# A two-layer network on one core: where the LoRA, decay, key and output-turning steps stand in the written order of an attention/RWKV stage

### What does this kernel compute?

```
xn = rms_norm(h); proj = xn @ w_in            # 1024 -> 7464 columns
y_a = attention(q, k, v) over the 64 best keys of an index score
y_b = sc_b * causal_conv(sc_c * sc_u)
y_c = rwkv7_time_mix(rw_z, ...)
h   = h + (sum_g sigmoid(gate_g) * (y_g @ w_branch_g)) @ w_out
h   = h + ffn(rms_norm(h))
```

```
zw    = w0 + tanh(lw) @ w_up                  # "lora", first half
decay = exp(-exp(-0.5) * sigmoid(zw))
a     = sigmoid(a0 + la @ a_up)               # "lora", second half
kk    = k * k_k;  kk = kk * rsqrt(max(sum_head(kk*kk), 1e-24))
kf    = k * (1 + (a - 1) * k_a)
scan over time of state, with -kk, kk*a, kf, v, decay and r
```

### What was edited?

`lora(0)` goes from the middle of unit uc2 to behind `kk_root` after uc1; `decay(0)` goes ahead of uc2's round, pv and turn, where it stood behind `kk_scale`; `keys(0)` goes ahead of uc3's round, pv and turn, where it stood behind them; `post(0)` and `post(1)` go from behind `tok(1)` after ga1 to behind `mask(1)` after cb1. No arithmetic is changed.

```diff
-    rwkv = [[], [("kk", 0)], [("lora_inputs", 0), ("kk_square", 0)], [("kk_sum", 0), ("kk_root", 0)], [("kk_inverse", 0)], [], []]
+    rwkv = [[], [("kk", 0)], [("lora_inputs", 0), ("kk_square", 0)], [("kk_sum", 0), ("kk_root", 0), ("lora", 0)],
+            [("kk_inverse", 0), ("decay", 0)], [("keys", 0)], []]
     for n, unit in enumerate(hosts):
         put(unit, *([("conv", n - 2)] if 2 <= n < 6 else []), *rwkv[n])
         put(unit, ROUND_NEXT, *[(name, n - lag) for name, lag in (("pv", 3), ("turn", 2), ("scores", 0)) if 0 <= n - lag < 4])
-    amid(("uc", 2), ("lora", 0))
-    put(("uc", 2), ("kk_spread", 0), ("kk_scale", 0), ("decay", 0))
-    put(("uc", 3), ("keys", 0))
-    put(("cb", 1), ("chunk", 0), ("mask", 0), ("chunk", 1), ("mask", 1))
+    put(("uc", 2), ("kk_spread", 0), ("kk_scale", 0))
+    put(("cb", 1), ("chunk", 0), ("mask", 0), ("chunk", 1), ("mask", 1), ("post", 0), ("post", 1))
...
-    put(("ga", 1), ("invert", 0), ("tok", 1), ("post", 0), ("post", 1))
+    put(("ga", 1), ("invert", 0), ("tok", 1))
```

### Where does the old version spend its time?

How to read it: one execution, slowest core, us unless ns; L and a number is a source line. 1 busy time by engine, 2 the same in 40 slices (tenths; PEclk the granted TensorE clock), 3 DMA queues, 4 the chain that set the end, 5 groups by cost and what they waited for, 6 DMA issues and landing times.

```text
span 1773.9 us, 31039 instructions
## 1 busy us (share of the span) xinstructions
PE 1722.0 (97%) x13152; PEld 1564.3 (88%) x13152; DVE 1131.5 (64%) x1601; ACT 930.5 (52%) x1368; POOL 164.7 (9%) x196
## 2 busy tenths in 40 slices
PE   6999999899999999999899999999999999999998
PEld 5988999899998988998899998888788988887887
DVE  5878455677666967455676766656765656567654
ACT  5483424455445573425354445665775456656742
POOL 0353500000000444400000000000000000000000
PEclk8999999999998999999899999999999999999998
DMA  5442433345544433523455454434335454343451
GB/s 202 167 143 98 136 122 119 141 172 186 190 167 144 160 119 108 173 100 116 145 191 192 169 189 166 166 119 166 119 143 209 147 191 150 134 166 119 156 197 52
DMA packets 48058, 268.36 MB, mean 151 GB/s; under 512 B 13552, under 2 KB 14448, under 8 KB 16176
## 3 DMA queue, kind: packets, MB, share of 16 engines
q1 hardware_dynamic: 38448, 264.80, 41.9%
q10 hardware_dynamic: 8704, 0.53, 0.3%
q0 software_dynamic: 768, 1.05, 0.2%
HBM read 264.52 MB, written 1.84 MB: 150 GB/s over the span
## 4 chain that ended last, share of the span: by engine, by line
PE 78%; DVE 14%; ACT 6%; issue 2%; POOL 1%; DMA 0%; SPq 0%; DVEq 0%; ACTq 0%
PE bank L1323 13%; PE bank L1324 13%; PE bank L1325 13%; PE bank L2337 8%; PE bank L2339 8%; PE bank L2338 8%; DVE w_low L861 4%; ACT arena L1982 1%; ACT arena L609 1%; PE bank L1435 1%; PE bank L1511 1%; PE bank L1512 1%; PE bank L2408 1%; PE bank L1513 1%; ACT w_high L546 1%
## 5 line engine op out<-in xcount | busy, mean ns | idle before, releaser
L861 DVE TENSOR_TENSOR w_low<-slab,w_high 128x2048 fp32r<-128x2048 f32 x250 | 577.3, 2312 | 250.2 <-ACT w_high L546 249.4
L1323 PE MATMUL bank<-act_high,w_high 128*128 128x256 f32 x2304 | 663.7, 288 | 8.8 <-DVE act_low L927 4.9
L1324 PE MATMUL bank<-act_low,w_high 128*128 128x256 f32 x2304 | 655.2, 284 | 0.0
L1325 PE MATMUL bank<-act_high,w_low 128*128 128x256 f32 x2304 | 655.0, 284 | 0.0
L546 ACT ACTIVATE w_high<-slab 128x2048 fp32r<-128x2048 f32 x250 | 474.2, 1898 | 162.8 <-PE bank L2339 80.3
L1323 PEld LDWEIGHTS bank<-act_high,w_high 128*128 128x128 f32 x2304 | 443.5, 192 | 19.3 <-issue 11.6
L1324 PEld LDWEIGHTS bank<-act_low,w_high 128*128 128x128 f32 x2304 | 443.8, 193 | 0.6 <-issue 0.5
L1325 PEld LDWEIGHTS bank<-act_high,w_low 128*128 128x128 f32 x2304 | 443.5, 192 | 0.0
L2337 PE MATMUL bank<-w_high,act_high 128*128 128x512 f32 x768 | 306.5, 399 | 0.0
L2339 PE MATMUL bank<-w_low,act_high 128*128 128x512 f32 x768 | 301.1, 392 | 0.0
L2338 PE MATMUL bank<-w_high,act_low 128*128 128x512 f32 x768 | 300.8, 392 | 0.0
(11 more groups left out here) (233 smaller groups left out, 1627.9 us busy)
## 6 DMA issues: line engine op xcount, KB each, us to landing
slab<-stream_a SPq DMA_DIRECT2D x144, 1024.0 KB, 4.8
slab<-stream_b SPq DMA_DIRECT2D x104, 1024.0 KB, 4.8
residual<-x_t SPq DMA_DIRECT2D x4, 256.0 KB, 4.0
lora_weights<-lora SPq DMA_DIRECT2D x2, 512.0 KB, 7.5
out_t<-residual SPq DMA_DIRECT2D x4, 256.0 KB, 2.2
d_inverse<-arena POOLq DMA_DIRECT2D x2, 256.0 KB, 3.8
constants<-common SPq DMA_DIRECT2D x1, 390.0 KB, 6.4
constants_a<-const_a SPq DMA_DIRECT2D x1, 368.0 KB, 9.1
```

What stands on the lines that cost most here:

```text
L861: line.did(line.eng.tensor_tensor(core.wl[u % PARTS][:, 0:SLAB_WIDTH[u]], core.slab[u % SLABS][:, 0:SLAB_WIDTH[u]], core.wh[u % PARTS][:, ...
L1323: eng.matmul(out, wh, xh, start=first, stop=False, skip_group_check=True)
L1324: eng.matmul(out, wh, xl, start=False, stop=False, skip_group_check=True)
L1325: return eng.matmul(out, wl, xh, start=False, stop=last, skip_group_check=True)
```

### What were the times without the change?

| what | value |
|---|---|
| median of 3 runs | 1777.03 us |
| profiled execution | 1775.76 us, span 1773.9 us |
| TensorE matmul busy | 1722.0 us, 97% of the span |
| TensorE weight load busy | 1564.3 us, 88% |
| VectorE busy | 1131.5 us, 64% |
| ScalarE busy | 930.5 us, 52% |
| GpSimd busy | 164.7 us, 9% |
| mean granted TensorE clock | 0.981 |
| HBM | 150 GB/s over the span |

### Faster or slower?

Run time went up by 2.2%.

The changed kernel takes 1815.8 us (median of 4 runs, 1814.61 to 1818.33) against 1776.39 us for the kernel before it on the same chip (4 runs, 1775.17 to 1778.94). The ratio is 1.0222, with a 95% interval of 1.0204 to 1.024: slower, by 39.4 us. The forecast was 1808 with a range of 1797 to 1820. The direction held; the size is 8 us above the forecast, a little beyond the third rival (1814).

The account below looks back on a forecast made before the run. TensorE, busy in 97% of the span, was taken as the bound. Stages a1 (+15.4) and a0 (+13.8) plus 2.2 for the clock gave +31.4 us on 1775.76 profiled, 1807.2; the median, 1.27 higher, gave 1808, range 1797 to 1820.

Parts of the forecast that it names:

- third rival: TensorE's clock stays low more often behind waits of 2.6, 8.7 and 2.4 us: 5.8 over the forecast, 1814; 17%.
- What bounds the kernel: TensorE, busy in 97% of the span; its waits and slow clock in both "a" stages hold 12.5 us to win.
- Lora ahead of pv(0), turn(1), scores(3): After kk_sum: 0.6 us idle in lora, then turn(1) waits 2.6 for lora's last sigmoid; +3.0 us a stage.
- Decay ahead of round and turn(2): After uc2: kk_spread waits 8.7 us for turn(2)'s first copy to free bank 6; +7.2 us a stage.
- Keys(0) ahead of pv(2): After uc3: pv(3) waits about 5 us for VectorE's pv(2) to free bank 7; +5.2 us a stage.
- Post behind mask(1): After cb1: post(0) waits 2.4 us, waits before keys(1) and chunk(2) go; net 0 in a1, -1.6 in a0.
- The sum: Stage a1 +15.4 us, a0 +13.8, together 29.2; with 2.2 for the clock, +31.4 in total.
- the clock in the sum: 2.2 us behind turn(1)'s waits, both stages; 1.5 kept behind the 8.7 us wait, at most 1.0 more a stage.
- VectorE held by GpSimd: GpSimd's convolution of uc2 may delay VectorE's scan and subtraction: 0 to +1.4 us a stage, taken as 0.
- fourth rival: GpSimd holds VectorE's scan behind uc2: +1.4 to +2.9 us, 1810; 12%.
- The first: Faster: turn(2)'s first copy leaves bank 6 by the reciprocal, so up to 12.5 us are won, 1764; 3%.
- The second: VectorE reaches pv(2) in time, so the 5.2 us a stage for keys(0) goes: 1798; 8%.

Follow-up runs that it names:

- spread_other_banks: The changed kernel with kk_spread writing banks 3 and 4 in place of 6 and 7, every engine's order kept; 1799.27 us, ratio 1.0132 to the kernel before.
- keys_only: The kernel before with only keys(0) moved, ahead of uc3's round, pv(2) and turn(3); 1792.06 us, ratio 1.0091.
- warm_all: The changed kernel with unused fp32 matmuls at three waits: 4 before turn(1), 20 before kk_spread, 12 before pv(3); 1812.26 us against the changed kernel's 1815.46.
- spread_amid_tok_first: The kernel before with kk_spread and kk_scale between the halves of uc3, and tok(0) ahead of keys(1); 1771.29 us against 1777.88, ratio 0.9963.
- post_only: The kernel before with only post(0) and post(1) moved, behind mask(1) after cb1; 1789.52 us, ratio 1.0072.
- warm: The changed kernel with 18 unused fp32 matmuls just before kk_spread's wait; 1813.01 us, ratio 1.0207 to the kernel before.
- decay_only: The kernel before with only decay(0) moved, ahead of the round and turn(2) after uc2; 1799.64 us, ratio 1.0133.

### Why was the prediction right in its mechanism and short in its size?

*What bounds the kernel.* Held. What was lost shows on TensorE, as idle time, slow clock and lora's stall. The 12.5 us that the change could win leave out the 0.30 before chunk(2), which the prediction names later: 13.1 in both stages.

*Lora ahead of pv(0), turn(1), scores(3): +3.0, and 1.1 for the clock.* Held: from the end of kk_sum (where lora begins now) to the end of uc2 the changed kernel takes 679.25 - 662.59 = 16.66 us where it took 652.94 - 640.50 = 12.44, +4.2. The wait was 2.13 for 2.6 forecast. Lora was 1.1 longer for 0.6; the trace shows 0.46 of that as the weight load's wait for the clamp, and the rest isn't traced. Slow clock behind turn(1)'s wait is the remaining 1.3.

*Decay ahead of round and turn(2): +7.2.* Held: 690.43 - 679.25 = 11.2 us from uc2's end to kk_spread (10.8 forecast) against 3.6. The chain is the one walked, and `spread_other_banks` shows it by taking the bank out of it. The 0.4 over is VectorE held by GpSimd (below).

*Keys(0) ahead of pv(2): +5.2. Missed on the low side by 2.5.* From kk_spread to pv(3) it is 715.05 - 690.43 = 24.62 us where it was 16.93: +7.7. The wait is 5.51 for "about 5", and `keys_only` has the same. What was mis-sized is the 9.2 us from kk_spread's start to the end of uc3, taken over "slow clock included, as after any of these waits": they are 11.26 us (11.66 in a0, 158.46 - 146.80), 2.0 of the 2.5. kk_spread itself was slow as well, which it was not behind 1.49 us, and the slow stretch behind it lasted longer.

*Post behind mask(1): 0 in a1. Missed by 1.7.* The wait was forecast at 2.4 us and measured at 1.01, but a slow clock in cb1 had been called hidden by it, "up to 2.4 us of it". pv(3) and cb1 took 725.43 - 715.05 = 10.4 us instead of 7.2: 3.2 lost, and the shorter wait gave only part of that back. With 1.01 + 3.2 for the 2.17 and 0.30 that went, the leg costs 1.7. The row at 725.54 shows why so little was hidden: VectorE itself waits 1.47 us for cb1's last matmul, and the masks stand behind the copy of cb1's result. So a slow cb1 delays the mask too. `warm_all` gives the exchange rate: at full clock the wait is 2.6, so it hid 1.6 of the 3.2 us. It also shows that the leg would have missed with a fast cb1, by the slow clock behind the longer wait.

*The sum.* By the forecast's own terms the four new waits less the old ones make 2.6 + 8.7 + 5 + 2.4 less 1.49, 2.17 and 0.60 = 14.4 us a stage, 28.9 in both; measured 27.0, so the waits were sized right and even a little high. The clock was forecast at +2.2 for turn(1)'s wait and -1.6 in a0, +0.6 on balance; TensorE's busy time says +14.0, of which lora's stall is 2 x 1.1, and 11.8 is left. **The step that failed is the clock in the sum:** "I keep 1.5, the nearest row" behind the wait of 8.7 us, with an upper bound of 1.0 more, where 3.8 were lost; and nothing at all for pv(3) and cb1 behind pv(3)'s new wait, where 3.4 were, half of them hidden. The bound was drawn from rows behind waits of 1.49 and 2.17 us. The runs show a wider spread, and the wait's length doesn't order it: 3.2 and 1.7 lost behind 2.0 us (`spread_amid_tok_first`), 3.0 to 3.4 behind 5.5, 1.7 and 2.1 behind 8.1 (`post_only`), 3.5 and 3.9 behind 9.07 (11.26 and 11.66 us against the 7.75 at full clock in `warm`). By legs, stage a1 lost 4.2 + 7.6 + 7.7 + 1.7 = 21.2 us where 15.4 and 1.1 for turn(1)'s clock were forecast. The third rival had the mechanism at the same prices, so it too stopped short (1814). All told, 27.0 + 14.0 us and the 1.5 of the start make the 42.5 us by which the profiled span grew; without the start's it is 41.0, and the medians say 39.4.

*VectorE held by GpSimd: 0 to +1.4 a stage, taken as 0.* The scan took 2.48 us (2.29 in the earlier trace rows), the subtraction behind it 1.45 where an undisturbed one of its shape takes 1.23, and two further instructions of keys(0), at 705.10 and 706.79, 1.58 each instead of 1.23: within the bounds, about 0.4 us in the second leg. Keys(0) as a whole took 11.52 us (702.65 to 714.17) for 11.25, as its first four instructions were faster (2.42 us for 2.79), so 0.3 ended in pv(3)'s wait. The other side of it is on GpSimd, in stage a1:

```profile
681.00 0.61 POOL L1843 TENSOR_TENSOR arena<-arena,vectors 128x256 f32<-128x256 f32 x1
...
682.48 2.48 POOL L1843 TENSOR_TENSOR arena<-arena,vectors 128x256 f32<-128x256 f32 x1
```

The same convolution instruction takes 0.61 us beside the reciprocal and 2.48 beside the scan, as long as the scan itself. The Trainium skill, "SBUF — State Buffer", section "Who interferes with whom", says that the two engines share a pair of ports under an exclusive lock. The trace agrees with the exclusion, but here the one kept out for nearly the whole instruction was GpSimd, while VectorE's scan and subtraction lost 0.2 us each; the prediction's fourth rival had it the other way round.

*The rivals.* The first (1764) would have needed kk_spread to find bank 6 empty at the reciprocal: it started 8.5 us after it (681.94 to 690.43). The second (1798, keys hidden) falls with the wait of 5.5 us. The fourth's share is the 0.4 us a stage above.

### What carries over to other kernels?

A step that is moved earlier on an in-order engine delays all that it overtakes; look there for the instruction that frees a buffer of the engine that bounds the kernel, and walk the queue to it, since that, and not the moved step's own consumer, set the price here (9.1 us a stage for a bank, undone by using another bank). Behind each new wait of TensorE count the slow work too: here it was three tenths of the whole loss (12 of 41 us). Don't size it by the wait's length, since 0 to 3.9 us were lost behind waits of 1.5 to 9 us in no order of length, and one wait of 2.0 cost 3.2 more than itself. A wait downstream gives only part cover if its releaser stands behind the slowed work. And take one part's cost alone for no more than that: the four parts alone summed to 60 us, together they cost 39.

### What did the runs show of the hardware?

The granted clock falls while TensorE idles, and it comes back late: the mean was 0.67 in the idle stretch itself, 0.50 in the 3.6 us behind it and 0.74 in the 7.7 us after that. Work that took 9.2 us behind a wait of 1.49 took 11.3 to 11.7 behind one of 9.07; yet 1.7 and 2.1 us were lost behind 8.1, and 3.2 and 1.7 behind 2.0. Matmuls with unused results in the wait kept kk_spread at 1.96 to 2.02 us instead of 3.75 in all four stages profiled with them, but held the clock to the end of uc3 in one of the four (7.75 us; 9.2 in the others), so such a filler doesn't hold the clock reliably; the 3 to 4 us that the medians and means gained are within the intervals. A GpSimd instruction of 0.61 us took 2.48 us beside a VectorE scan of 2.48. Profiles also differ at places that no edit touches: `keys_only` has 0.77 for 0.89 over 15 us in two of them, 1.7 us each. And executions of one kernel differ by some microseconds as a whole (`decay_only` 1794.45 to 1805.73, with a mean clock of 0.977 to 0.97), which limits what a single profile can say.
